# Laying each expert-weight cell as one 8 KB run per partition, in a two-layer hybrid trunk with a mixture of experts

## The edit

Gate and up are read as `"e (p k) f -> p e k f"`: row 8p + k goes to partition p, so the four rows that a cell takes for a partition are adjacent, 8 KB in one run. Down is read as `"e (p j k) d -> p e j k d"`: row 4p + 2j + k, again 8 KB in one run. The runs of two neighbouring partitions are now 16 KB apart, and a cell's 1 MB is every other 8 KB of 2 MB. Source and destination are both written as one run of 2048 floats.

The other operands are put in the same order by the instructions that write them. ScalarE's copy to `xtok` reads its PSUM bank in order and writes feature 8p + k to column 128k + p. VectorE's product into `HACT` reads in order and writes column 4p + j to 128j + p. Both therefore write each float 512 bytes from the one before it, where they wrote in order. No instruction is added, and TensorE's are as they were. The same is done in the branch for crowded experts.

```diff
+        def by_down(ap):
+            return ap.rearrange("c (j p) -> c p j", j=FT)
+        def in_down(ap):
+            return ap.rearrange("c (p j) -> c p j", j=FT)
...
                 if c < 4:
-                    w = A[("w_gate_exp", "w_up_exp")[c // 2]][l].rearrange("e (k p) f -> p e k f", p=P)
-                    return w[:, bass.ds(e, 1), 4 * (c % 2):4 * (c % 2) + 4, :].rearrange("p a k f -> p (a k) f")
-                w = A["w_down_exp"][l].rearrange("e (j k p) d -> p e j k d", p=P, k=2)
-                return w[:, bass.ds(e, 1), c - 4, :, :].rearrange("p a k d -> p (a k) d")
+                    w = A[("w_gate_exp", "w_up_exp")[c // 2]][l].rearrange("e (p k) f -> p e k f", p=P)
+                    return w[:, bass.ds(e, 1), 4 * (c % 2):4 * (c % 2) + 4, :].rearrange("p a k f -> p (a k f)")
+                w = A["w_down_exp"][l].rearrange("e (p j k) d -> p e j k d", p=P, k=2)
+                return w[:, bass.ds(e, 1), c - 4, :, :].rearrange("p a k d -> p (a k d)")
...
-                dst = cell(l, n).rearrange("p (k f) -> p k f", k=4 if c < 4 else 2)
-                sp.dma_start(dst, expert_of(l, i * 2 + a, c)).then_inc(expert_landed(l, n)[0], 16)
+                sp.dma_start(cell(l, n), expert_of(l, i * 2 + a, c)).then_inc(expert_landed(l, n)[0], 16)
...
-                    act.activation(xtok[:, g // 2, (g % 2) * 512:(g % 2 + 1) * 512], ps[:, g, :], ACT.Copy).then_inc(S("htok"), 1)
+                    dst = xtok[:, g // 2, :].rearrange("t (k p) -> t p k", k=KT)[:, (g % 2) * 64:(g % 2 + 1) * 64, :]
+                    act.activation(dst, ps[:, g, :].rearrange("t (p k) -> t p k", k=KT), ACT.Copy).then_inc(S("htok"), 1)
...
-                    tt(HACT, SIL, ps[:, 3, :], ALU.mult).then_inc(S("hact"), 1)
+                    tt(by_down(HACT), in_down(SIL), in_down(ps[:, 3, :]), ALU.mult).then_inc(S("hact"), 1)
```

More of the change, by code:

```diff
@@ L371, in _ @@
                                 sp.wait_ge(S(f"o{l}_used"), it * PER_EXPERT + (c + 1 - PER_EXPERT))
-                                sp.dma_start(slot(c, 4 if c < 4 else 2), expert_of(l, e, c)).then_inc(S(f"o{l}_landed"), 16)
+                                sp.dma_start(ring[:, c, :], expert_of(l, e, c)).then_inc(S(f"o{l}_landed"), 16)
                     sp.wait_ge(S(f"o{l}_used"), (NE * (T // CAP - 1) + 1) * PER_EXPERT)
@@ L1557, in moe @@
                             dve.wait_ge(S(f"o{l}_used"), it * PER_EXPERT + 4)
-                            tt(O_ACT, O_SIL, ps[0:CAP, 3, :], ALU.mult).then_inc(S(f"o{l}_v"), 1)
+                            tt(by_down(O_ACT), in_down(O_SIL), in_down(ps[0:CAP, 3, :]), ALU.mult).then_inc(S(f"o{l}_v"), 1)
                             dve.wait_ge(S(f"o{l}_p"), it * 4 + (3 - 4))
```

## The program it belongs to

```python
hg = jnp.einsum('td,edf->tef', t, w_gate)     # w_gate (16, 1024, 512)
hu = jnp.einsum('td,edf->tef', t, w_up)       # w_up   (16, 1024, 512)
act = jax.nn.silu(hg) * hu * combine[:, :, None]
return jnp.einsum('tef,efd->td', act, w_down).reshape(b, l, d)   # w_down (16, 512, 1024)
```

## Baseline

| | |
|---|---|
| time, median of 3 runs | 1210.39 us (1208.24 to 1213.44) |
| the profiled execution's own time | 1212.59 us |
| its span | 1210.6 us |
| TensorE busy | 1039.0 us, 86% of the span |
| VectorE, ScalarE, GpSimd busy | 264.2, 195.8, 33.4 us |
| moved by the DMA queues | 302.84 MB, 250 GB/s over the span |
| chain that ended last: TensorE line 275 | 71% of the span |
| chain that ended last: DMA into ring of w_up | 9% of the span |

### Its profile

How to read it: one execution, slowest core, us unless ns; L and a number is a source line. 1 busy time by engine, 2 the same in 40 slices (tenths; PEclk the granted TensorE clock), 3 DMA queues, 4 the chain that set the end, 5 groups by cost and what they waited for, 6 DMA issues and landing times.

```text
span 1210.6 us, 12943 instructions
## 1 busy us (share of the span) xinstructions
PE 1039.0 (86%) x5342; PEld 670.0 (55%) x5342; DVE 264.2 (22%) x531; ACT 195.8 (16%) x402; POOL 33.4 (3%) x34
## 2 busy tenths in 40 slices
PE   0799999774479879999999789977897999999985
PEld 0477776543357664444444358855885544444433
DVE  0335000565510250000000030037045200000003
ACT  0310111434210132000000030131103210000002
POOL 5000100210000000000000000000000000000000
PEclk9789999987879969999999989977597899999997
DMA  9769999301046717999999924421132499999990
GB/s 306 285 235 339 357 347 337 128 1 35 5 161 249 282 35 282 404 404 405 405 405 405 379 93 149 144 99 70 39 124 115 177 403 403 403 403 403 404 352 35
DMA packets 132865, 302.84 MB, mean 250 GB/s; under 512 B 5261, under 2 KB 40855, under 8 KB 126551
## 3 DMA queue, kind: packets, MB, share of 16 engines
q1 hardware_dynamic: 124576, 294.67, 65.3%
q10 hardware_dynamic: 7479, 6.74, 1.7%
q0 software_dynamic: 768, 0.83, 0.4%
HBM read 298.81 MB, written 3.41 MB: 250 GB/s over the span
## 4 chain that ended last, share of the span: by engine, by line
PE 73%; DMA 12%; DVE 8%; ACT 3%; issue 2%; POOL 1%; ACTq 0%; POOLq 0%; DVEq 0%; SPq 0%
PE ps L275 71%; DMA ring<-in_w_up_exp_dram 9%; PE ps L439 3%; DMA xtok<-in_x_sample_dram 2%; ACT wide L1049 1%; POOL xpad L428 1%; DVE rstd L1214 1%; DVE tiny L1343 1%; DMA ring<-in_w_ada_dram 1%; ACTq L927 0%; DVE wide L1509 0%; DVE wide L1507 0%; DVE zs L1317 0%; DVE wide L1368 0%; ACT L967 0%
## 5 line engine op out<-in xcount | busy, mean ns | idle before, releaser
L275 PE MATMUL ps<-ring,wide 128*64 128x512 f32 x768 | 230.0, 595 | 16.8 <-DMA ring<-in_w_up_exp_dram 15.3
L275 PE MATMUL ps<-hT,ring 128*128 128x256 f32 x640 | 144.9, 386 | 0.0
L275 PEld LDWEIGHTS ps<-ring,wide 128*64 128x64 f32 x768 | 71.6, 137 | 123.2 <-issue 121.3
L275 PEld LDWEIGHTS ps<-hT,ring 128*128 128x128 f32 x640 | 122.3, 193 | 27.9 <-issue 11.3
L275 PE MATMUL ps<-wide 128*128 (+4 forms) x512 | 87.5, 344 | 7.6 <-DVE wide L1303 3.3
L275 PEld LDWEIGHTS ps<-wide 128*128 128x128 f32 (+1 forms) x512 | 74.6, 194 | 16.9 <-DVE wide L1303 4.1
L275 PEld LDWEIGHTS ps<-wide,xtok 128*128 128x128 f32 x512 | 62.7, 204 | 17.3 <-issue 11.4
L275 PE MATMUL ps<-wide,xtok 128*128 (+1 forms) x512 | 65.8, 290 | 5.1 <-DVE wide L1509 5.1
L1529 DVE TENSOR_TENSOR wide<-wide,ps 128x512 f32<-128x512 f32 x16 | 11.0, 687 | 233.4 <-PE ps L275 233.4
L275 PE MATMUL ps<-xpad,wide 128*64 128x512 f32 x128 | 57.7, 593 | 1.6 <-DMA ring<-in_w_up_exp_dram 1.6
L275 PE MATMUL ps<-zs,wide 128*64 128x512 f32 x128 | 58.4, 598 | 0.0
(11 more groups left out here) (251 smaller groups left out, 1054.0 us busy)
## 6 DMA issues: line engine op xcount, KB each, us to landing
ring<-in_w_up_exp_dram SPq DMA_DIRECT2D x56, 1024.0 KB, 13.8
ring<-in_w_ada_dram SPq DMA_DIRECT2D x48, 1024.0 KB, 8.1
ring<-in_w_gate_exp_dram SPq DMA_DIRECT2D x24, 1024.0 KB, 13.8
ring<-in_w_in_even_dram SPq DMA_DIRECT2D x16, 1024.0 KB, 6.0
xbc<-in_w_gate_exp_dram SPq DMA_DIRECT2D x16, 1024.0 KB, 13.6
qT<-in_w_gate_exp_dram SPq DMA_DIRECT2D x16, 1024.0 KB, 15.4
ring<-in_w_down_exp_dram SPq DMA_DIRECT2D x16, 1024.0 KB, 13.8
zs<-in_w_down_exp_dram SPq DMA_DIRECT2D x16, 1024.0 KB, 13.8
```

Source lines behind the costliest of these rows:

```text
L275: return pe.matmul(out, lhsT, rhs, start=first, stop=last, skip_group_check=shared)
```

## On the chip

Change in run time: -1.6%.

The changed kernel takes 1191.33 us (median of 4 runs, 1190.57 to 1192.08), the kernel before 1211.16 us beside it (1208.24 to 1213.44). The ratio is 0.9838, 95% interval 0.9814 to 0.9861: 16.8 to 22.5 us faster, 19.8 by the medians. (The 1211.16 is the median of four executions, one more than in the table of before, which has 1210.39.) The profiled execution took 1190.77 us, its span is 1188.8.

The account below looks back on a forecast made before the run. Weight supply at 404 GB/s was taken to bound late pairs of the expert stages. Gain 18.5 us from rate less 0.7 for scattered writes is 17.8; 1210.4 - 17.8 = 1192.6, say 1193 us; range 1187 to 1212.

Parts of the forecast that it names:

- The supply sets the late pairs' pace, and only its rate counts: Expert stages: weights at 404 GB/s take 31.15 us a pair, TensorE 28.41; the DMA queue never runs dry.
- The price of 8 KB runs from the w_ada loads: First layer's w_ada loads, in 8 KB runs, show 421 GB/s; 422 taken for all expert cells, 29.82 us a pair.
- what would still be felt: Wait for weights left after the change in the two expert stages: 1.4 us and 0.7 us.
- the shortfall: Time by which weights come more slowly than TensorE eats them: 19.2 us over seven pairs before, 9.9 at 422 GB/s.
- the reserve: Twelve cells filled ahead of each expert stage cover 8.5 us of lateness in layer 0 and 9.2 in layer 1.
- The ceiling of 20.6: Most that faster weights can give: 10.67 us lost in layer 0's pairs plus 9.96 in layer 1's.
- Scattered writes: Product into HACT grows by 0.35 us, felt in each stage's last pair, 0.7 us in all; xtok copies cost 0.
- The cover: Copies to xtok have 2.1 us free before the gather, which also waits for VectorE; each may reach 1.1 us.
- A part of the rate only: Rival for the expert stages: the rate reaches 415 or 410 GB/s, not 422, giving 1199.6 or 1204.8 us; chance 0.13.
- a ceiling of the stage at 404: Rival: the expert stages' rate is limited elsewhere, packets change nothing, only strided writes are left, 1211 us; chance 0.11.
- The slower pattern: Rival: partitions 16 KB apart in memory make expert cells slower than before, 1218 to 1234 us as priced; chance 0.14.
- SP's issue: SP issues the same 192 DMAs with fewer runs each; the queue is never dry, so quicker issue gives nothing.

Follow-up runs that it names:

- e3: Changed kernel with its spread over 2 MB and scattered writes, but gate and up back in 2 KB runs, down in 4 KB; 1210.14 us, ratio 0.9997 to the kernel before.
- e8: Kernel before the change with the tile ring allocated after all others instead of first; 1210.44 us, ratio 0.9999 to the kernel before.
- e9: Kernel before the change with ring's six cells as six tiles of their own at the same place; 1210.87 us, a single run.
- e4: Changed kernel with 8 KB runs kept, but each cell again one piece of 1 MB; 1191.45 us, ratio 0.9851 to the kernel before.
- e1: Changed kernel with down cells and the product into HACT as before, gate and up in 8 KB runs; 1190.27 us, ratio 0.9837 to the kernel before.
- e7: Kernel before the change, leaving out half the bytes of each down cell in pairs 1 to 7; 1191.45 us, ratio 0.9848 to the kernel before.
- e11: The changed kernel itself measured once more, with no edit; 1191.50 us, ratio 0.9843 to the kernel before.

## Review

### Why the prediction was right

*The supply sets the late pairs' pace, and only its rate counts.* Shown: 404 GB/s with 2 and 4 KB runs gives the old time in four kernels (before, e3, e8, e9), 425 the new time in two layouts (changed, e4), and fewer bytes at the old run length give it too (e7).

*The price of 8 KB runs from the w_ada loads.* I took 422, with 428 and 415 as bounds; it is 425. The one w_ada window that I rested on was 2.5 us long and held a single cell's worth of bytes; that it came within 1% was partly luck.

*The sum.* Gain by the rate: forecast 18.5 us, measured 20.1 in the steps. The term that was mis-sized is what would still be felt (1.4 and 0.7 us). At 425 a pair is 29.61 us, the shortfall over seven pairs 8.4; and the reserve is a little larger than I had it, because 0.44 and 0.07 us of the last steps, which I had booked as wait for weights, are not: 19.2 - 10.2 = 9.0 and 19.2 - 9.9 = 9.3 us. 8.4 is under both, so nothing is felt, by less than a microsecond of room. (The reserve is known only roughly: at e1's 423 GB/s the shortfall is 9.4 us, just above both, and its steps show nothing felt either.) The ceiling of 20.6 that I gave was for the same reason 0.5 too high.

*Scattered writes.* VectorE's came out at 1.05 us against 1.04 forecast (0.71 ns per float). The price came from a row of 16 floats that lie 16 bytes apart, not 512; nothing in the trace said that it would carry over, and so close a match is partly luck. ScalarE's copies last longer than I took them, 1.10 instead of 0.96 us, but they overlap and occupy the engine for 0.94 us each. The cover holds: the four copies run without a gap from 440.83, 3.77 us, to 444.60, and VectorE's last line 1517 ends at 445.92. 1.3 of the 2.1 us of slack are left. Felt: 0.33 us twice, 0.7 forecast.

*The sum against the time.* 20.1 - 0.7 = 19.4 us by the trace; 19.8 by the medians; 17.8 forecast.

*The rivals.* A part of the rate only, and a ceiling of the stage at 404: both are out by the 425 of the plateaus. The slower pattern: e3 and e4 hold the length and the spread apart, and the spread costs nothing at this pitch.

The Trainium skill's rule of three cycles per packet (DMA: Bandwidth & Descriptors, Why small descriptors are slow) would have ended at 415 GB/s from the mean of 404, and the trace is 10 above it. But I had its comparison with the rows wrong: 409 to 421 is a step of 2.9%, which is not wider than the rule's 3.5%; only 384 to 421 is. Taken from the better stretches alone, 409 and 422, the rule gives 424 (an estimate), and the 425 agrees with it. What it leaves out is the slower stretch.

The Trainium skill's warning of pitches of 512 KB and more (DMA: Bandwidth & Descriptors, Latency and other measured facts) is not touched by e3 and e4, since no run here has such a pitch.

*SP's issue* was left out of the sum, rightly. SP spends 0.33 us on each cell now, where it spent 2.3 on an up cell before (medians). That is no fixed price of a DMA with 512 runs: in e7, which issues gate and up as before but has fewer bytes queued, SP spends 0.58 us on an up cell, and e7 is as fast as the changed kernel.

### What to carry to other kernels

Where a window of the profile is flat at a rate below what other windows of the same trace reach, compare the packets' sizes in both; the longer run of the one prices the change in the other. Then ask for how much of the stage the reserve covers the shortfall: a supply 5% faster gave 1.6% here, because TensorE's own pace was 9% under the old supply's and 4% under the new one's, and the stage is only eight pairs long. And if the operand that has to be permuted to match is written by an instruction with cover, the permutation is nearly free: here it cost 0.7 ns per float on either engine, and 0.7 us in the kernel, for the two products that had no cover.

### What I had not expected

The same kernel comes to its first expert pair at different times: the first product into `HACT` of the changed kernel starts at 468.45 us in one profiled execution and at 470.79 in another, and e4's at 465.79. Most of the 2.3 us between the two executions of the changed kernel arises at TensorE's 16 products of `hT` with a constant at 33 us, which take 3.69 us in one and 5.48 in the other (e11), at a granted clock of 1.00 in both. Why is not shown:

```profile
33.41 3.69 PE L283 MATMUL ps<-hT,cst 128*128 128x256 f32 x16 [1.42 <-ACT hT L971]
```

```profile
34.01 5.48 PE L283 MATMUL ps<-hT,cst 128*128 128x256 f32 x16 [1.42 <-ACT hT L971]
```

In e4 these products take 3.69 us too; there the window from 46 to 70 us has a granted clock of 0.72, in the changed kernel 0.58.

Two profiled spans may therefore differ by some microseconds before the stage that one wants to compare. Where TensorE sets the pace, the seven steps of the changed kernel repeat to 0.01 us between the two executions (196.59 and 196.59, 196.24 and 196.24), and it was these, not the spans, that separated the theories. Where the weights set it they repeat less well: the four kernels with the old run lengths need 206.82 (before), 206.87 (e8), 206.24 (e9) and 206.01 us (e3) in layer 0.
